# A step's projection evacuated ahead of the finished slot's division, and all-zero masks left out, in the latent attention of a residual block

## What was changed

Masks are kept for the last four key blocks of each slot in place of the last five (the first slot had four already), and the table of masks has 12 entries in place of 14. The fifth-last block's mask was zero for every core. In VectorE's program the evacuation of step t's unit stands at the head of the step, ahead of the division of the slot that ended at step t-2.

```diff
-NMM = 14
+NMM = 12
...
 def mml_idx(s, kb):
-    if s == 0:
-        return kb
-    off = kb - (NKB[s] - 5)
-    return None if off < 0 else 4 + 5 * (s // 2) + off
+    off = kb - (NKB[s] - 4)
+    return None if off < 0 else 4 * (2 if s == 0 else s // 2) + off
...
     def c_dve():
         for t in range(NT + 4):
+            for u in mplace.get(t, []):
+                munit_evac(u, 7)
             q = t - 2
             if 0 <= q < NT and last_of(q):
                 h, s, j, c = mslot(q)
...
             if q >= 0 and q % 20 == 19:
                 dve.wait_ge(s_omq, 4 * (q // 20 + 1))
                 dve.tensor_copy(sqmH[:], sqm[:, :, 0:2]).then_inc(s_omh, 1)
-            for u in mplace.get(t, []):
-                munit_evac(u, 7)
         dve.wait_ge(s_mu, len(munits) + 1)
```

## What the kernel has to compute

```python
def mla_attention(q_nope, q_rope, k_nope, k_rope, v):
    S = q_nope.shape[1]
    scale = MLA_QK_DIM ** -0.5
    outs = []
    for q0 in range(0, S, Q_BLOCK):
        q_end = q0 + Q_BLOCK
        s_nope = jnp.einsum('bqhd,bkhd->bhqk', q_nope[:, q0:q_end], k_nope[:, :q_end])
        s_rope = jnp.einsum('bqhd,bkd->bhqk', q_rope[:, q0:q_end], k_rope[:, :q_end])
        scores = (s_nope.astype(jnp.float32) + s_rope.astype(jnp.float32)) * scale
        t_chunk = (q0 + jnp.arange(Q_BLOCK)) // CHUNK
        s_chunk = jnp.arange(q_end) // CHUNK
        mask = s_chunk[None, :] <= t_chunk[:, None]
        p = jax.nn.softmax(jnp.where(mask, scores, -jnp.inf), axis=-1)
        outs.append(jnp.einsum('bhqk,bkhd->bqhd', p.astype(v.dtype), v[:, :q_end]))
    return jnp.concatenate(outs, axis=1)
```

## Where the time went without the edit

| what | value |
|---|---|
| median of 3 timed runs | 2038.9 us (2029.13 to 2080.31) |
| the profiled execution's own time | 2023.28 us |
| its span, slowest core | 2022.2 us |
| TensorE busy over the span | 1853.9 us (92%) |
| VectorE, ScalarE busy over the span | 793.4 us (39%), 770.0 us (38%) |
| latent attention, 663 to 910 us: TensorE busy | 220.23 of 247.00 us |
| latent attention: ScalarE, VectorE busy | 128.94 us, 80.45 us |
| granted TensorE clock in that stretch | 0.99 of full speed |

### Profiler output for the unedited kernel

One profiled execution on the slowest core, in us unless ns is written; L12 is line 12 of the kernel. 1 busy time (PEld: TensorE's weight loads), 2 busy tenths in 40 slices (PEclk: granted clock), 3 DMA queues, 4 the chain that ended last, 5 costly groups with the idle time before them and its releaser, 6 DMA issues.

```text
span 2022.2 us, 36567 instructions; the slowest of 8 cores (2017.1 to 2022.2 us)
## 1 busy us (share of the span) xinstructions
PE 1853.9 (92%) x13776; PEld 1323.2 (65%) x13776; DVE 793.4 (39%) x1118; ACT 770.0 (38%) x1252; POOL 96.4 (5%) x185
## 2 busy tenths in 40 slices
PE   1678999999998888989989999999999998999994
PEld 0335777777775666674448888888888885444442
DVE  3565144444446333324564444444444442001032
ACT  2444366666678445553663222222222221101010
POOL 0000000000000000000000000000000001000000
PEclk9889999999999999999999999999999999999997
DMA  9333211112102830004334443434434355744445
GB/s 207 118 99 67 42 22 31 34 22 43 22 2 44 139 56 8 8 1 147 126 118 99 77 82 66 84 69 79 79 68 85 66 103 113 117 75 82 74 132 180
DMA packets 41769, 155.96 MB, mean 77 GB/s; under 512 B 4600, under 2 KB 6008, under 8 KB 39160
## 3 DMA queue, kind: packets, MB, share of 16 engines
q0 software_dynamic: 28048, 97.00, 28.2%
q1 hardware_dynamic: 13552, 56.63, 8.8%
HBM read 233.83 MB, written 16.78 MB: 124 GB/s over the span
## 4 chain that ended last, share of the span: by engine, by line
PE 80%; DMA 7%; DVE 4%; ACT 4%; issue 3%; SPq 0%; DVEq 0%; ACTq 0%; POOLq 0%
PE psA L1369 15%; PE psB L1369 15%; PE psA L1484 6%; PE psB L1484 6%; PE psB L713 5%; PE psB L718 4%; DMA xa<-x_p 3%; DMA out<-xo 2%; PE psB L715 2%; PE psA L1166 2%; PE psA L1168 2%; PE psA L790 2%; PE psA L771 2%; PE psB L800 2%; PE psA L367 1%
## 5 line engine op out<-in xcount | busy, mean ns | idle before, releaser
L1369 PE MATMUL psA<-h2T,wu 128*128 128x258 bf16 x2752 | 309.7, 273 | 0.7 <-DVE Y L1404 0.7
L1369 PE MATMUL psB<-h2T,wu 128*128 128x258 bf16 x2752 | 309.7, 273 | 0.0
L1369 PEld LDWEIGHTS psA<-h2T,wu 128*128 128x128 bf16 x2752 | 268.8, 98 | 34.8 <-issue 1.0
L1369 PEld LDWEIGHTS psB<-h2T,wu 128*128 128x128 bf16 x2752 | 268.9, 98 | 33.8
L880 DVE TENSOR_TENSOR Am<-EZ,EC 128x516 bf16<-128x516 f32 x160 | 111.4, 696 | 208.3 <-ACT EC L844 208.1
L1380 ACT ACTIVATE A<-psB,gp_s 128x1032 f32<-128x1032 f32 x44 | 53.4, 1213 | 252.7 <-PE psB L1369 250.4
L1047 ACT ACTIVATE Pm<-psA 128x516 bf16<-128x516 f32 x160 | 95.6, 597 | 106.7 <-PE psA L1008 68.2
L1380 ACT ACTIVATE A<-psA,gp_s 128x1032 f32<-128x1032 f32 x44 | 53.3, 1211 | 212.0 <-PE psA L1369 209.8
L844 ACT ACTIVATE EC<-psA 128x516 f32<-128x516 f32 x160 | 95.8, 599 | 89.2 <-PE psA L790 89.1
L1396 DVE SCALAR_TENSOR_TENSOR A<-psB,gp_s,A 128x1024 f32<-128x1024 f32 x44 | 56.5, 1284 | 185.2 <-ACT A L1380 185.2
L1484 PE MATMUL psA<-wdp,G 128*128 128x512 bf16 x528 | 121.7, 385 | 5.9 <-DVEq L165 5.9
(11 more groups left out here) (241 smaller groups left out, 2814.1 us busy)
## 6 DMA issues: line engine op xcount, KB each, us to landing
wu<-wup_p POOLq DMA_DIRECT2D x88, 512.0 KB, 7.7
wdp<-wdn_p POOLq DMA_DIRECT2D x44, 512.0 KB, 5.3
xa<-x_p SPq DMA_DIRECT2D x32, 512.0 KB, 10.0
wo<-w_o POOLq DMA_DIRECT2D x4, 2048.0 KB, 17.8
xr<-x_own SPq DMA_DIRECT2D x8, 1024.0 KB, 8.7
x1s<-yv SPq DMA_DIRECT2D x8, 1024.0 KB, 5.6
xo<-x1s SPq DMA_DIRECT2D x16, 512.0 KB, 4.8
out<-xo SPq DMA_DIRECT2D x16, 512.0 KB, 5.6
```

Source lines behind the costliest of these rows:

```text
L1369: r = mm(PS(4 * hh + s, 0, CH), wu[i][hh][:, k, :], h2T[:, k, s, 0:CH], start=(k == 0), stop=(k == 15))
```

## Forecast, written ahead of the run

The prediction took TensorE to set the pace where the change acts; about 12 us from ten stalls and 2.6 us from masks made 14 to 15 us off, giving 2024 us, range 2009 to 2038 us.

## On the chip

New time over old: 0.993, so faster.

The changed kernel took 2014.06 us (median of 8 runs), the kernel before 2027.85 us in the 8 runs beside it. The ratio is 0.993, with a 95% interval of 0.9911 to 0.9948; 0.007 x 2027.85 = 14.2 us came off, by the interval 10.5 to 18.0 us.

The account below looks back on a forecast made before the run.

Parts of the forecast that it names:

- TensorE waits ten times at the one bank of the projection units: Latent attention: a unit's evacuation stands behind a slot's division ten times, 7.3 us in six and 5.4 us in four.
- the ten stalls: TensorE's waits where a division meets a unit, second and sixteenth steps; evacuating first removes them, about 12 us.
- The masks: Mask matmuls left out, 3 a head, 24 in all at 0.11 us each: 2.6 us off TensorE's path.
- The reserve: Left-out mask matmuls are on TensorE's path except where it waits for an exponential anyway; no size given.
- The sum: Ten stalls, about 12 us, and masks, 2.6 us, together take 14 to 15 us off.
- The way to the other side: Later division delays ScalarE's square and next exponentials, 0.4 us at 32 slot ends: 13 us added, about 2052 us.
- Later stages pass it on: Stages after the change are bound by TensorE, start behind a barrier and should pass the whole gain on.

## Review

### Why the prediction was right

The kernel became 14.2 us faster (ratio 0.993, interval 0.9911 to 0.9948), and the main cause is that TensorE no longer waits for a projection unit's evacuation behind a slot's division. (A unit is one tile of the next head's projection, made in the one PSUM bank kept for units; a slot is 256 queries of a head.) With the evacuation moved ahead and all masks kept, the latent attention, 241.4 us from its first score matmul to its last, lost 12.95 of the 14.35 us that it lost with both parts, and the whole kernel 13.0 us.

- **TensorE waits ten times at the one bank of the projection units.** This was the forecast's main step, and it was right. VectorE works its program off in order, so an evacuation whose data was ready at 698.68 us stood behind a division that waited for ScalarE's reciprocal until 699.26 us, and started at 700.07. The Trainium skill, page "PSUM — Partial Sum Buffer", section "Engine vs sequencer instructions", calls the queues of ScalarE and VectorE strictly first in, first out. The trace agrees: the evacuation waited those 1.39 us with its input done. TensorE's ten waits for such evacuations, 7.3 us in six at a head's second step and 5.4 us in four at its sixteenth, are absent from the trace of the changed kernel. With only the second step's evacuations moved ahead, the 7.3 us went down to 0.7 us, the four stayed at 5.4 us, and the latent attention lost 6.65 us.
- **What they are worth.** The forecast took about 12 us for the ten stalls. The order alone brought 12.95 us. The sum of TensorE's own idle time ahead of those units, 12.7 us, which the forecast had read, would have been the better figure. All of it came back, since no other wait took its place: with the order alone TensorE's waits for the reciprocal (5.2 us) and ahead of key units (`kn`, 2.6 us) were as before. ScalarE had room: in this stretch it is busy for half the time, and its exponentials still waited 92.0 us for TensorE after the change.
- **The division's wait is a chain and not one cost.** With the evacuation placed between the division's multiplication and its scaling, behind the reciprocal still, the ten waits fell from 12.7 to 7.8 us and the latent attention by 5.0 us. So over a third of the cost, 4.9 of 12.7 us, was one short scaling with its gap, and the rest the reciprocal and the multiplication.
- **The masks.** The forecast took 24 mask matmuls of 0.11 us, 2.6 us, with the reserve that they do not count where TensorE waits for an exponential anyway. This was the term that was mis-sized: the masks left out alone brought 1.8 us, and 1.4 us (228.45 - 227.05) on top of the new order. The reserve named the wrong wait. What went missing is new idle time at the units' bank, in two of the three steps that lost a mask: TensorE's waits for the `kn` evacuation grew from 2.6 to 3.2 us, and gaps of 0.2 us ahead of units went from 8 to 13. TensorE came to the unit 0.11 us sooner and found the bank still in use. The Trainium skill, page "Perfetto Trace Analysis", section "Matmuls", advises that independent groups of matmuls rotate through several PSUM banks so that the evacuation of one overlaps the next. The rows that are left, 3.2 us in 10 waits at a single bank, agree in kind; no run here tried a second bank.
- **The sum.** 14 to 15 us were forecast; 14.2 us were measured by the times, and 14.35 us from the first score matmul to the last. Part of that is luck: the order gave 0.95 us more than its term and the masks 0.8 to 1.2 us less than theirs.
- **The way to the other side.** It was feared that a later division would hold ScalarE's square and with it the next exponentials, 0.4 us at each of 32 slot ends. Of the 32 divisions five start later behind their reciprocal, by about 1 us in all: four at the sixteenth step, which go from 0.10 or 0.24 us behind it to 0.37 or 0.38 us, and one at the second step of the third head, from 0.24 to 0.61 us, where VectorE was idle for 0.35 us before it, and the cause stays open. The square's waits for the division went from 8.0 to 8.4 us in all, not by 13 us.
- **Later stages pass it on.** Right. From the last score matmul to the first one of the output projection that reads `oT_sb` it was 23.4 to 23.9 us before and 22.5 to 24.0 us after by core, and the first half of the up projection's matmuls (those into `psA`) spread over 598.2 to 598.3 us in both. From the last score matmul to a core's end the median of the eight cores is 1117.7 us before and 1117.55 us after.
- **The time itself.** 2024 us were forecast and 2014.06 us measured, inside the range of 2009 to 2038 us. The 10 us between them are the starting point: the forecast began at 2038.9 us, the median of three runs, and eight runs of the same kernel have a median of 2027.85 us.

### What to carry to other kernels

On an engine that works in order, put the instruction that frees a buffer of the bottleneck ahead of one that waits for a third engine; the waits to look for in the profile are few, long and all at one line, and their number matches the steps in which the two meet. Count the meetings from the program and add up the bottleneck's idle time ahead of them: here that sum was 12.7 us, and the reorder returned 12.95 us. It can be counted on only where the buffer's users have no other late input. A matmul that is left out of a stage with a single-buffered handover may return only part of its time, here 1.8 of 2.6 us, since where the buffer is not yet free it becomes waiting.

### What had not been expected of the hardware

In the rows of this stage an instruction of VectorE that does not depend on the one ahead of it, and whose input is ready, starts before that one's recorded end, and one that depends on it by a semaphore starts behind it. In the kernel before, the scaling started 0.10 us after the end of the multiplication that it needs, while the evacuation started at 700.07 us, 0.08 us ahead of the scaling's recorded end (699.79 + 0.36 = 700.15). With the evacuation placed between them, it started at 702.36, 0.08 us ahead of the multiplication's end (702.44), and the scaling came 0.09 us ahead of the evacuation's end. That is why the placing between the two returned 0.46 us at a step and not the scaling's 0.36 us.
